# The order of the products of the recurrence's output and of the own tokens' attention output on TensorE

### What is the reference?

```python
# HGRN2, for each of 8 heads (dv = 128): what the chunk itself gives, and what the state before it gives
o_intra = jnp.einsum('bhncs,bhnsv->bhncv', A, vc)
o_inter = jnp.einsum('bhncd,nbhdv->bhncv', qg, s_prev)
o = (o_intra + o_inter)...
# differential attention, for each of 8 heads
p = jax.nn.softmax(s, axis=-1).reshape(b, 2, DA_HEADS, lq, lk)
pd = p[:, 0] - lam * p[:, 1]
return jnp.einsum('bhqk,bhkv->bqhv', pd, v.astype(jnp.float32))
```

### What does the change do?

The same products are issued in another order; operands and targets stay. In the recurrence's output the two heads of a pair, which lie on different column tiles, take turns, product by product. In the attention of the own tokens the loop over the three tiles of keys is moved outside the loop over the four heads of a group, so that the four column tiles take turns.

```diff
-            for h in range(HEADS):
-                to = ps[LO_AT * (h % 2):LO_AT * (h % 2) + LO_AT, 6, h // 2 * DV:h // 2 * DV + DV]
-                pe.matmul(to, a_T[:, LO_AT * h:LO_AT * h + LO_AT], i_tok[0][:, h * DV:h * DV + DV], start=True, stop=False)
-                pe.matmul(to, qg_own[:, h, :], s_in[:, h, :], start=False, stop=False)
-                ins = pe.matmul(to, qg_smp[:, h, :], s0[:, h, :], start=False, stop=True)
+            for c in range(4):
+                two = [(h, ps[LO_AT * (h % 2):LO_AT * (h % 2) + LO_AT, 6, c * DV:c * DV + DV]) for h in (2 * c, 2 * c + 1)]
+                for h, to in two:
+                    pe.matmul(to, a_T[:, LO_AT * h:LO_AT * h + LO_AT], i_tok[0][:, h * DV:h * DV + DV], start=True, stop=False)
+                for h, to in two:
+                    pe.matmul(to, qg_own[:, h, :], s_in[:, h, :], start=False, stop=False)
+                for h, to in two:
+                    ins = pe.matmul(to, qg_smp[:, h, :], s0[:, h, :], start=False, stop=True)
             done(ins, "o_hg")
 
             run_to("gda1", 11)
             for g in range(2):
-                for j in range(4):
-                    h = 4 * g + j
-                    for n in range(3):
+                for n in range(3):
+                    for j in range(4):
+                        h = 4 * g + j
                         ins = pe.matmul(ps[32 * j:32 * j + 32, 7, g * DV:g * DV + DV], pT_own[n][:, 32 * h:32 * h + 32],
                                         v_tok[n][:, h * DV:h * DV + DV], start=n == 0, stop=n == 2)
             done(ins, "o_own")
```

### Where does the old version spend its time?

The page is one execution under the profiler, slowest core; times in us unless marked ns, Lnnn a source line. Parts: engine busy times, 40 slices in busy tenths (PEclk is TensorE's granted clock), DMA queues, the critical chain, the costliest instruction groups (busy, mean ns, idle before and its releaser), DMA issues.

```text
span 917.0 us, 11610 instructions; the slowest of 8 cores (908.9 to 917.0 us)
## 1 busy us (share of the span) xinstructions
PE 798.9 (87%) x4408; PEld 550.2 (60%) x4408; DVE 738.0 (80%) x755; ACT 608.2 (66%) x672; POOL 89.9 (10%) x92
## 2 busy tenths in 40 slices
PE   4699899999999999967798788888878778977997
PEld 4688789888988887644454455544444434433443
DVE  6886877788677876439999799999888888877877
ACT  4465666566566675437588687877767767766865
POOL 6704002210010033200000000000000000000000
PEclk9899899999999999968899798998888998899999
DMA  8899988999989999599999999999999999999995
GB/s 256 228 339 285 336 284 274 321 342 320 333 284 308 345 315 347 210 317 321 339 326 339 328 339 322 344 314 350 323 345 326 343 320 349 325 341 324 339 329 192
DMA packets 80816, 289.29 MB, mean 315 GB/s; under 512 B 10097, under 2 KB 10193, under 8 KB 80758
## 3 DMA queue, kind: packets, MB, share of 16 engines
q1 hardware_dynamic: 73640, 266.77, 87.8%
q0 software_dynamic: 7120, 21.77, 7.9%
HBM read 285.91 MB, written 2.57 MB: 315 GB/s over the span
## 4 chain that ended last, share of the span: by engine, by line
PE 38%; DMA 30%; DVE 22%; ACT 5%; issue 2%; SPq 1%; POOL 0%; DVEq 0%; ACTq 0%; POOLq 0%
DMA raw<-w_stream 29%; PE ps L1126 17%; DVE w_lo L742 16%; PE ps L1156 13%; ACT w_hi L475 4%; DVE x_lo L783 2%; DMA raw<-cv,page_at 2%; SPq L369 1%; PE ps L1137 1%; DVE gu L760 1%; PE ps L1172 1%; PE ps L1373 1%; PE ps L1187 1%; PE ps L1227 1%; ACT junk L498 0%
## 5 line engine op out<-in xcount | busy, mean ns | idle before, releaser
L742 DVE TENSOR_TENSOR w_lo<-raw,w_hi 128x1024 fp32r<-128x1024 f32 (+1 forms) x505 | 597.3, 1223 | 150.4 <-ACT w_hi L475 146.6
L475 ACT ACTIVATE w_hi<-raw 128x1024 fp32r<-128x1024 f32 (+1 forms) x505 | 513.7, 1052 | 215.2 <-PE ps L1126 91.8
L1156 PE MATMUL ps<-w_lo,pack_b 128*104 128x512 f32 x416 | 155.9, 460 | 27.6 <-DVE w_lo L742 26.2
L1156 PE MATMUL ps<-w_hi,pack_b 128*104 128x512 f32 x416 | 150.9, 447 | 22.9 <-ACT w_hi L475 22.1
L1126 PE MATMUL ps<-x_hi,w_hi 128*128 128x264 f32 x512 | 134.3, 297 | 15.4 <-ACT w_hi L475 10.4
L1126 PE MATMUL ps<-x_lo,w_hi 128*128 128x264 f32 x512 | 130.8, 289 | 0.0
L1156 PEld LDWEIGHTS ps<-w_lo,pack_b 128*104 128x104 f32 x416 | 72.2, 193 | 89.7 <-DVE w_lo L742 70.5
L1126 PEld LDWEIGHTS ps<-x_hi,w_hi 128*128 128x128 f32 x512 | 99.2, 194 | 23.4 <-ACT w_hi L475 13.6
L1156 PEld LDWEIGHTS ps<-w_hi,pack_b 128*104 128x104 f32 x416 | 76.0, 191 | 60.6 <-ACT w_hi L475 29.6
L1126 PEld LDWEIGHTS ps<-x_lo,w_hi 128*128 128x128 f32 x512 | 99.4, 194 | 1.3
L1156 PE MATMUL ps<-w_lo,pack_a 128*104 128x512 f32 x288 | 93.8, 407 | 5.4 <-DVE w_lo L742 5.3
(11 more groups left out here) (276 smaller groups left out, 537.3 us busy)
## 6 DMA issues: line engine op xcount, KB each, us to landing
raw<-w_stream SPq DMA_DIRECT2D x504, 512.0 KB, 18.1
x_raw<-xT SPq DMA_DIRECT2D x3, 528.0 KB, 14.5
bias_rows<-bias_vec POOLq DMA_DIRECT2D x1, 848.0 KB, 11.8
x_raw<-xT SPq DMA_DIRECT2D x2, 264.0 KB, 6.4
s<-st POOLq DMA_DIRECT2D x1, 512.0 KB, 14.3
h_p<-s_in POOLq DMA_DIRECT2D x1, 512.0 KB, 9.2
h_s<-s POOLq DMA_DIRECT2D x1, 512.0 KB, 11.1
bias_p<-bias_rows POOLq DMA_DIRECT2D x4, 112.0 KB, 9.2
```

The costliest lines, as they stand in the source:

```text
L475: act.activation(w_hi[n % BUFS][:, cols], slot[:, cols], ACT.Copy).then_inc(hi_ready, 1)
L742: dve.tensor_tensor(w_lo[n % BUFS][:, cols], raw[SLOT[PLACE[WEIGHTS[n]]]][:, cols], w_hi[n % BUFS][:, cols].bitcast(F32), ALU.subtract).th ...
L1156: mm = pe.matmul(ps[0:PACK, bank + b, :], x[:, k0 + q, :], w[:, 512 * b:512 * b + 512], start=q == 0 and w is hi_w, stop=q == SETS[name] - ...
```

### What were the times without the change?

| | us |
|---|---|
| median of 3 runs | 920.43 (919.39 to 922.62) |
| span of the profiled execution, slowest core (core 7) | 917.0 |
| spans of the 8 cores | 908.9 to 917.0 |
| TensorE busy, core 7 | 798.9 (87%) |
| VectorE busy, core 7 | 738.0 (80%) |
| DMA, core 7 | 289.29 MB, mean 315 GB/s |

### Did it help?

The kernel now needs 1.0% less time.

| | before | after |
|---|---|---|
| median, us | 919.91 (4 runs) | 910.88 (4 runs) |
| ratio to before, with its 95% interval | | 0.9899 (0.9875 to 0.9922) |
| span of the profiled execution, slowest core, us | 917.0 (core 7) | 908.2 (core 6) |
| spans of the 8 cores, us | 908.9 to 917.0 | 900.3 to 908.2 |
| TensorE busy on that core, us | 798.9 | 791.8 |

The kernel became about 9 us faster: 919.91 - 910.88 = 9.0, and by the ratio 9.3 us, with 7.2 to 11.5 as its interval.

What follows compares the result with a forecast made beforehand. TensorE's small products were taken to stall the HBM stream. Savings of 5.4 us and 2.2, perhaps 3, made about 8; less about 1 us of new waiting, 7 us were taken: 913.5 us, range 910 to 917.5.

Steps and rivals of the forecast that it cites:

- What bounds the kernel where the change acts: From 365 to 385 us TensorE's small products keep the ring full; the HBM stream stands still for about 9.6 us.
- The own attention: Second of the two blocks: 48 products at the value pages' 0.036 us each take 1.7 us for 7.11, saving 5.4.
- The recurrence's output: First of the two blocks: 16 of 24 products step on after 0.22 us instead of 0.36, saving 2.2 us, perhaps 3.
- The new waiting: Between the two blocks: ScalarE and VectorE still have their granules and the normalisation, about 1 us of new waiting.
- The way to the other side: Behind the stage: earlier page transfers and weights meet the same full HBM, the stream gives the gain back, ending at 920 us.

### Why the prediction came out, and which terms were off

The prediction said 913.5 us, a gain of 7, in a range of 910 to 917.5. The measured 910.88 us lies in the range, 0.9 us above its lower end, and the gain was 9.0 us. What bounds the kernel was read rightly; of the terms of the sum, the first of the two blocks was mis-sized.

*What bounds the kernel where the change acts.* The prediction said that TensorE's small products hold the ring full, so that the stream from HBM stands still for about 9.6 us, and that what the stream gets back moves everything behind it. This held, and it is the main cause of the outcome: the hole (the part of the DMA share that is missing from 1, times the length of the stretch) was 9.1 us in the mean of the cores between 330 and 400 us before and 0.8 us after the change, and the 8.3 us between them come close to the 9.0 us of the median. With further products left out of the changed kernel (5.7 us of TensorE's work) it took 921.39 us beside 919.62 for the changed kernel on the same chip: with the hole closed, TensorE's time in this stage is worth nothing more. The prediction let the granules wait behind the small products on TensorE itself; in the trace before, part of the way led over ScalarE, which waited 8.66 us for the last product of the recurrence's output ahead of its normalisation, while VectorE waited 11.28 us for the next granule that ScalarE rounds.

*The own attention.* The prediction took the rate of the value pages, 0.036 us for a record, and expected 1.7 us for 7.1, a saving of 5.4. Measured 1.86 us, a saving of 5.25.

The Trainium skill ("TensorE: Matmul & The Clock Gate", Part 3: Packing small matmuls — row/col tiling) tells to put the outputs of small products on different 32-partition slices, so that they run at the same time, and gives 2.38 times for three column tiles and 512 columns. The trace agrees in kind: 7.11 / 1.86 = 3.8 times with four tiles taking turns and 128 columns. The outputs lay on the four tiles before too; the gain came when neighbours in the order of the program did.

*The recurrence's output.* This term was mis-sized. The prediction counted the 16 products that change from a step of 0.36 us to one of 0.22 and came to 2.2 us, perhaps 3. Measured 3.7: 7.5 us became 3.8. The step that failed is to read 0.22 us as the price of a product beside the other tile. In the trace after, two products on two tiles step on together in the same 0.37, 0.37 and 0.22 us in which one did, so that the price is half of each step, the short one too.

*The new waiting.* The prediction took off about 1 us for ScalarE and VectorE, which normalise between the blocks. TensorE waited 0.67 us for their result `og` on every core, where it had not waited before. At the request for the last page 8.6 of the 3.7 + 5.25 = 8.95 us had arrived; that the 0.35 us missing there are part of this wait is not shown. So this term was too large by a third or more. With the measured terms the sum is 3.7 + 5.25 - 0.67 = 8.3 us, as much as the hole shrank; the prediction called 5.4 and 2.2 to 3 about 8 and took off 1. The larger of the two misses is thus the recurrence's output (0.7 to 1.5 us); the interval of the gain, 7.2 to 11.5 us, is too wide to place the rest of the 2 us between 7 and the measured 9.0.

*The way to the other side.* The prediction feared that the later stream, with eight cores pulling, gives the gain back. No sign of that was seen: from 385 to 880 us the DMA share is 1.00 on every core before (1.01 on one) and 1.00 on every core after, at 331 to 334 GB/s before and 332 to 333 after. In the mean of the cores the last block of the attention over the pages (the new tokens' keys) started 12.0 us earlier (385.4 us for 397.4), while the spans shrank by 9.4 us (904.6 for 914.0); but 1.5 of the 12.0 us lay ahead of the first product that the change moves (357.9 us for 359.3). That the rest of the difference is time in which TensorE was ahead of the stream is an inference, in line with the run in which 5.7 us less of its work brought nothing.

*Why the order matters.* With neighbours on different targets but on the same column tile, and nothing accumulating, the two blocks took 6.4 and 6.17 us, for 7.5 and 7.1 before and 3.8 and 1.86 with the change. So the column tile makes the larger part of the gain (2.6 of 3.7 us and 4.3 of 5.25), and the shared target or the accumulation, which that run removed together, about 1 us in each block; which of the two was not separated.

*The two blocks at the end.* With the recurrence's output alone in the new order the ratio was 0.9989 (0.994 to 1.0039), with the own attention alone 0.9933 (0.9863 to 1.0003); both intervals hold no change. Over the runs with all eight cores at a granted clock of 0.92 or more each of the two shows: 920.2 and 919.3 us for 923.0, 2.8 and 3.7 us less, and in the mean of the eight cores 4.0 and 3.8. At the request for the last page the parts are 3.7 and 5.0 us, and add up to the whole change's 8.6; either part alone left a hole of about 4 us (4.2 and 3.9). How the gain at the end divides to better than about 1 us stays open.

### What carries over to other kernels?

When a kernel is bound by its stream, look for the stretch in which the DMA share falls below 1: here the microseconds that were missing there (9.1) were about what a faster TensorE could win (9.0), and they reached the end, with a share of 1.00 behind the stretch. Where small products write 32 or 64 columns, try an order in which neighbours lie on different column tiles. A line of the same kernel that already does so gave the price (1.7 us forecast, 1.86 measured); a single step out of a mixed order did not (2.2 us forecast, 3.7 measured).

### What did the runs show of the hardware?

Two column tiles of 64 taking turns ran the 24 products in half the time (7.5 to 3.8 us), four of 32 in about a quarter (7.11 to 1.86). The Trainium skill ("TensorEngine Tiling (Array Packing)", Key Properties) says that different tiles can load weights and multiply in parallel; the trace agrees, with 48 records in 1.86 us, of which each spans 0.27 to 0.29 us.

A page asked for earlier while the DMA share was 1 did not come as much earlier: with further products left out of the changed kernel the last page's request came 2.9 us sooner in the mean of the cores, it took 16.6 us for 11.7 from the request to the use, and the page was used 2.1 us later.

Behind the stage, where TensorE idles, its granted clock fell to half (1.2 GHz), before and after the change. The engines by stretch of the kernel before, core 7 (TensorE busy for 1.36 of 5 us, then at half), and of the kernel after, core 6 (2.31 of 5 us, then at half):

```profile
390.00:395.00 5.00, 1.36 (x28) 0.60 (x18) 1.93 (x8) 0.00 (x0) 0.00 (x0) 0.85 1.00 311
395.00:400.00 5.00, 1.08 (x16) 0.60 (x16) 0.00 (x0) 0.00 (x0) 0.00 (x0) 0.50 1.01 326
```

```profile
380.00:385.00 5.00, 2.31 (x54) 1.66 (x53) 3.28 (x9) 0.00 (x0) 0.00 (x0) 1.00 0.92 321
385.00:390.00 5.00, 2.64 (x44) 1.70 (x48) 0.00 (x0) 0.00 (x0) 0.00 (x0) 0.51 1.02 341
390.00:395.00 5.00, 5.00 (x23) 3.25 (x16) 2.38 (x2) 3.63 (x8) 0.00 (x0) 0.50 1.01 343
```

The 16 records of a value page take 1.08 us there for 0.57 at the full clock. The DMA share is near 1 in these stretches; what the lower clock costs at the end was not isolated.
